# A two-block transformer on one core: the first half gathers all first-table expert rows, then the second table's through sixteen buffers, and norms hold no expert work

**Profiler page.** How to read it: one execution, slowest core, us unless ns; L and a number is a source line. 1 busy time by engine, 2 the same in 40 slices (tenths; PEclk the granted TensorE clock), 3 DMA queues, 4 the chain that set the end, 5 groups by cost and what they waited for, 6 DMA issues and landing times.

```text
span 2728.6 us, 26707 instructions
## 1 busy us (share of the span) xinstructions
PE 2042.1 (75%) x9570; PEld 1436.5 (53%) x9570; DVE 1342.6 (49%) x2958; ACT 416.6 (15%) x1058; POOL 1087.1 (40%) x1089
## 2 busy tenths in 40 slices
PE   8899989999988877987999999988842203333454
PEld 6788778886565666875677765543720000000111
DVE  3201146202423899986654445410588896674100
ACT  2311131001441112112200012331200000000000
POOL 2000002000000454454464544342277767777775
PEclk9899889997968888997899989998875555555688
DMA  6244339542404996998899999786599989999998
GB/s 236 68 149 152 127 101 382 197 151 71 141 32 162 355 347 230 388 372 326 309 402 357 406 366 338 267 279 249 212 395 398 363 331 403 408 398 383 410 409 351
DMA packets 214725, 779.14 MB, mean 286 GB/s; under 512 B 23891, under 2 KB 26515, under 8 KB 213571
## 3 DMA queue, kind: packets, MB, share of 16 engines
q0 software_dynamic: 155136, 564.97, 53.9%
q1 hardware_dynamic: 57272, 207.44, 21.6%
q10 hardware_dynamic: 2187, 5.04, 0.5%
HBM read 770.77 MB, written 6.58 MB: 285 GB/s over the span
## 4 chain that ended last, share of the span: by engine, by line
PE 52%; POOL 15%; DVE 12%; issue 12%; DMA 7%; ACT 2%; ACTq 0%; DVEq 0%; POOLq 0%
PE bank L549 38%; POOL main L491 15%; PE bank L713 5%; DMA main<-in_peer_v,idxT 5%; PE bank L617 2%; PE bank L652 2%; PE bank L668 2%; DMA main<-in_peer_u,idx 2%; PE bank L659 1%; PE bank L625 1%; DVE main L1416 1%; DVE top_i L1370 0%; DVE top_i L1367 0%; PE bank L884 0%; DVE main L1321 0%
## 5 line engine op out<-in xcount | busy, mean ns | idle before, releaser
L549 PE MATMUL bank<-main,ring 128*128 128x256 f32 x4864 | 1081.6, 384 | 26.3 <-DVE main L1571 11.4
L549 PEld LDWEIGHTS bank<-main,ring 128*128 128x128 f32 x4864 | 931.3, 193 | 183.1 <-issue 25.1
L491 POOL DMA_INDIRECT main<-in_peer_u,idx x512 | 537.2, 1049 | 434.0 <-DVE dots L1416 162.5
L713 PE MATMUL bank<-main,score_a 128*32 128x512 f32 x2048 | 346.9, 810 | 447.1 <-DMA main<-in_peer_v,idxT 447.1
L491 POOL DMA_INDIRECT main<-in_peer_v,idxT x512 | 513.6, 1003 | 409.0 <-PE bank L713 271.8
L713 PEld LDWEIGHTS bank<-main,score_a 128*32 128x32 f32 x2048 | 72.0, 132 | 685.0 <-issue 683.9
L1416 DVE CUSTOM_DVE_ANT_0 main<-main 128x1024 f32<-128x1024 f32 x256 | 313.6, 1225 | 128.7 <-DMA main<-in_peer_u,idx 122.9
L1416 DVE CUSTOM_DVE_ANT_0 main<-main,h_a 128x1024 f32<-128x1024 f32 x256 | 313.6, 1225 | 97.0 <-DMA main<-in_peer_u,idx 89.4
L974 ACT ACTIVATE main<-bank 128x256 f32<-128x256 f32 (+4 forms) x346 | 146.4, 438 | 866.5 <-PE bank L549 811.0
L549 PE MATMUL bank<-ring,main 128*128 128x512 f32 (+3 forms) x624 | 238.8, 542 | 1.7 <-DMA ring<-in_w_stream 0.9
L484 POOL DMA_DIRECT2D main<-in_w_ada x48 | 25.3, 533 | 450.3 <-DVE main L1591 450.3
(11 more groups left out here) (218 smaller groups left out, 1329.0 us busy)
## 6 DMA issues: line engine op xcount, KB each, us to landing
ring<-in_w_stream SPq DMA_DIRECT2D x370, 512.0 KB, 4.9
main<-in_w_ada POOLq DMA_DIRECT2D x48, 512.0 KB, 7.2
main<-in_peer_u,idx POOLq DMA_INDIRECT x512, 6.7
main<-in_peer_v,idxT POOLq DMA_INDIRECT x512, 7.4
main<-in_sub_keys SPq DMA_DIRECT2D x2, 1024.0 KB, 10.1
main<-rows_d SPq DMA_DIRECT2D x1, 1536.0 KB, 10.7
main<-in_xT ACTq DMA_DIRECT2D x1, 1024.0 KB, 5.0
main<-in_memT POOLq DMA_DIRECT2D x1, 1024.0 KB, 8.6
```

The source lines that it names most:

```text
L491: gp.indirect_dma_start(rows_buf[:, slot, :], None, table, bass.IndirectOffsetOnAxis(ap=where, axis=0)).then_inc(landed[slot], 16)
L549: ins = pe.matmul(o, lhsT, rhs, **kw)
L713: last = mm(y_bank[half][g * CG:(g + 1) * CG, :], w_wide[:, lo:lo + CG], (v_rows, u_rows)[second][:, slot, half * 512:(half + 1) * 512], s ...
```

**Starting point.**

| | us |
|---|---|
| median of three executions | 2735.01 |
| lowest, highest | 2730.37, 2740.18 |
| profiled execution | 2730.72 |
| its span | 2728.6 |
| PE busy | 2042.1 (75%) |
| VectorE (DVE) busy | 1342.6 (49%) |
| GpSimd (POOL) busy | 1087.1 (40%) |
| ScalarE (ACT) busy | 416.6 (15%) |

**Task.**

```python
def first_block(x, mem, ...):
    ...
    x = x + rmsnorm(ym, g_norm[l, 3])
    hf = rmsnorm(x, g_norm[l, 4])
    yf = jnp.square(jax.nn.relu(hf @ w_up[l])) @ w_down[l]
    x = x + rmsnorm(yf, g_norm[l, 5])

def _peer(h, w_pq, sub_keys, peer_u, peer_v):
    qp = (h @ w_pq).reshape(b, s, PEER_HEADS, 2, PEER_HALF)
    sc = jnp.einsum("bshpd,hpnd->bshpn", qp, sub_keys)
    s1, i1 = lax.top_k(sc[..., 0, :], PEER_TOPK)
    s2, i2 = lax.top_k(sc[..., 1, :], PEER_TOPK)
    ...
    expert = e1 * N_KEYS + e2
    gate = jax.nn.softmax(top_s, axis=-1)
    ...
        u = jnp.take(peer_u, e_c, axis=0)
        a = jnp.einsum("bcd,bchkd->bchk", h_c, u)
        w = g_c * jax.nn.gelu(a)
        vv = jnp.take(peer_v, e_c, axis=0)
        return jnp.einsum("bchk,bchkd->bcd", w, vv)
```

**Modification.** GpSimd's order becomes one list. In the first half all 256 first-table gathers come first, then 200 of the second table alone, through the buffers of both tables (sixteen); 56 gathers instead of 48 are held back for the second half. In the second half the order stays, the held ones starting at the fourth gather. The pace of the first half's work follows: one dot every 2.2 us of the modelled clock, then batches from 30 us after the last dot at 1.9 us a gather. Routing is cut into pieces that are put between dots. On TensorE batches are placed up to 16 us early where a norm waits for VectorE and otherwise up to 6 us late; VectorE and ScalarE place no expert work inside a norm. The memory norm of the start goes between the first matmuls, the norm after the adaptive rows has its sums ahead of them, and the second half's first norm is computed in the first half's `h2` stage.

```diff
-V_HELD = 48
-HELD_FROM, HELD_STEP = 8, 2
+V_HELD = 56
+HELD_FROM, HELD_STEP = 4, 2
...
+def gather_order():
+
+    order = [("u", m) for m in range(HALF_ROWS)] + [("v", m) for m in range(HALF_ROWS - V_HELD)]
+    for m in range(HALF_ROWS):
+        order.append(("u", HALF_ROWS + m))
+        held, off = divmod(m - HELD_FROM, HELD_STEP)
+        if off == 0 and 0 <= held < V_HELD:
+            order.append(("v", HALF_ROWS - V_HELD + held))
+        if m >= V_LAG:
+            order.append(("v", HALF_ROWS + m - V_LAG))
+    return order + [("v", HALF_ROWS + m) for m in range(HALF_ROWS - V_LAG, HALF_ROWS)]
...
 class Pace:
-    HEAD, PAIR, TAIL = 2.3, 3.4, 1.9
+    DOT, BEGIN, ROW = 2.2, 30.0, 1.9
...
-        first = self.mark[0, "pq"] + 12.0
-        return first + self.HEAD * min(n, V_LAG) + self.PAIR * max(n - V_LAG, 0)
+        return self.mark[0, "pq"] + 12.0 + self.DOT * n
...
-        if V_LAG + i < HALF_ROWS:
-            return self.dot(V_LAG + i) + 4.0
-        if i < P:
-            return self.dot(HALF_ROWS - 1) + (V_LAG + i - HALF_ROWS + 1) * self.TAIL + 4.0
-        return self.dot(HALF_ROWS - 1) + 38.0 + (i - P) * self.TAIL
+        return self.dot(HALF_ROWS - 1) + self.BEGIN + self.ROW * i
...
+            EARLY, LATE, _ = 16.0, 6.0, 0.0
             def tick(us):
                 clock[0] += us
                 if experts_now[0] is not None:
-                    experts_now[0].until(clock[0])
+                    experts_now[0].until(clock[0] - LATE)
+            def fill():
+
+                if experts_now[0] is not None:
+                    experts_now[0].until(clock[0] + EARLY)
...
             def spread():
                 norms[0] += 1
+                fill()
                 pe.wait_ge(S["diag_ready"], norms[0])
...
                 linear_tok(hT, 4, 512, first_wait=h_block)
-                linear_fm(hT, 8)
+                if hf == 0:
+                    sums(KB)
+                linear_fm(hT, 4)
+                if hf == 0:
+                    spread()
+                linear_fm(hT, 4)
...
+                    sums(KB)
                     for s in range(2, 6):
+                        if s == 4:
+                            spread()
                         for half in range(2):
                             b = bank()
                             results(mm(b[:, :], ones[:, :], mod[:, s, half * 512:(half + 1) * 512], start=True, stop=True))
...
                 mark("h2")
-                tick(6.0)
+                if hf == 0:
+                    sums(KB, sq=sq_next)
+                clock[0] += 6.0
+                fill()
...
             def spread(sums_out, std=std, rstd=rstd):
                 norms[0] += 1
-                evacuated(sums_out + 1)
+                ve.wait_ge(S["lin_evacuated"], sums_out + 1)
...
-                    route(r0)
-                    yield pace.dot(n0)
-                    route(r0 + 1)
+                    for r in (r0, r0 + 1):
+                        for _ in route(r):
+                            yield pace.dot(n0)
...
-                        if j % TOPK == 8 and n // TOPK + 2 < r0 + TH * HEADS:
-                            route(n // TOPK + 2)
+                        if j % TOPK == 6 and n // TOPK + 2 < r0 + TH * HEADS:
+                            routing = route(n // TOPK + 2)
+                        if j % TOPK >= 6 and routing is not None:
+                            yield pace.dot(n) + 1.3
+                            next(routing, None)
```

More of the change, by code:

```diff
@@ L49, with gather_slots @@
 SEC_W = 1056
[L52 to L63, removed]
+def gather_order():
[8 more added lines that the diff above has]
+    return order + [("v", HALF_ROWS + m) for m in range(HALF_ROWS - V_LAG, HALF_ROWS)]
+GATHERS = gather_order()
+def gather_slots():
+    slots, user, uses = {}, [None] * (U_BUFS + V_BUFS), [0] * (U_BUFS + V_BUFS)
+    for kind, n in GATHERS:
+        alone = n // HALF_ROWS and n % HALF_ROWS >= HALF_ROWS - V_LAG or n < HALF_ROWS - V_HELD
+        if kind == "u":
+            slot = n % U_BUFS
+        elif n < HALF_ROWS and alone:
+            slot = (U_BUFS + n) % (U_BUFS + V_BUFS)
+        elif alone:
+            slot = (n - 2 * HALF_ROWS + V_LAG) % (U_BUFS + V_BUFS)
+        else:
+            slot = U_BUFS + n % V_BUFS
+        uses[slot] += 1
+        slots[kind, n] = slot, uses[slot], user[slot]
+        user[slot] = kind, n
+    return slots
+SLOTS = gather_slots()
 def token_of(n):
@@ L101 @@
          [c for c in range(N_CHUNKS) if not FIRST_CHUNK["kv_mem_k"] <= c < FIRST_CHUNK["q_mem"]]]
-OUTS = (("ss0", 1), ("ss_mem", 1), ("sgu_v", 2), ("pool_c", 4), ("sgu_u", 4), ("v_attn", 2), ("q_attn", 4), ("k_attn", 1), ("sp", 4), ("pooled", 4),
+OUTS = (("ss0", 1), ("sgu_v", 2), ("ss_mem", 1), ("pool_c", 4), ("sgu_u", 4), ("v_attn", 2), ("q_attn", 4), ("k_attn", 1), ("sp", 4), ("pooled", 4),
         ("gate0", 8), ("branch0", 8), ("gate1", 8), ("branch1", 8), ("gate2", 8), ("branch2", 8), ("out", 8), ("ss1", 1),
-        ("kv_mem_k", 4), ("ss2", 1), ("kv_mem_v", 2), ("q_mem", 4), ("o_mem", 8), ("ss3", 2), ("up", 32), ("down", 8), ("ss5", 1), ("mod", 9), ("ss6", 1),
+        ("kv_mem_k", 4), ("ss2", 1), ("kv_mem_v", 2), ("q_mem", 4), ("o_mem", 8), ("ss3", 2), ("up", 32), ("down", 8), ("ss5", 1), ("mod_cols", 1), ("ss6", 1), ("mod_rows", 8),
         ("cq", 5), ("misc", 2), ("ss_latent", 2), ("fox_v", 2), ("uq", 4), ("ukv", 4), ("fox_q", 2), ("fox_k", 2), ("fcum", 1),
-        ("kT", 4), ("qT", 4), ("fkT", 4), ("fqT", 4), ("x_tok", 4), ("o2", 4), ("h2T", 4), ("pq", 32))
-ONCE = ("ss_mem", "kv_mem_k", "kv_mem_v", "mod")
+        ("kT", 4), ("qT", 4), ("fkT", 4), ("fqT", 4), ("x_tok", 4), ("o2", 4), ("ss_next", 1), ("h2T", 4), ("pq", 32))
+ONCE = ("ss0", "ss_mem", "kv_mem_k", "kv_mem_v", "mod_cols", "mod_rows", "ss_next")
 LIN = [{}, {}]
@@ L251, in build @@
         sqT = region(S0, KB, W)
+        sq_next = region(F0 + 2048, KB, W)
         g_sgu_row = region(Z0, 512)
@@ L302, in build @@
         ada_ring = region(V0, ADA_RING, D)
-        u_rows = region(U0, U_BUFS, D)
-        v_rows = region(V0, V_BUFS, D)
+        expert_rows = region(U0, U_BUFS + V_BUFS, D)
         ring = sb("ring", [P, RING, CH])
@@ L334, in sm @@
             return small[:, at[0] - n:at[0]]
-        std, rstd = sm(TH), sm(TH)
+        std, rstd, std_next, rstd_next = sm(TH), sm(TH), sm(TH), sm(TH)
         silu_c, c_now = sm(KB), sm(1)
@@ L391, in build @@
         ada_landed = [sem(f"ada_landed{i}") for i in range(ADA_RING)]
-        u_landed = [sem(f"u_landed{i}") for i in range(U_BUFS)]
-        v_landed = [sem(f"v_landed{i}") for i in range(V_BUFS)]
+        row_landed = [sem(f"row_landed{i}") for i in range(U_BUFS + V_BUFS)]
         block = ctx.enter_context(nc.Block())
@@ L447, in _ @@
                 sp.dma_start(sub_keys, T["sub_keys"]).then_inc(S["sub_in"], 16)
-                weights(hf, o2 + RING - 1, pq)
                 if hf == 0:
@@ L451, in _ @@
                     sp.dma_start(xT, T["xT"][1]).then_inc(S["x_in"], 16)
+                weights(hf, o2 + RING - 1, pq)
                 weights(hf, pq, pq + RING)
@@ L488, in _ @@
             gp.dma_start(rows_d, mod[0:1, 2:5, :].rearrange("p a b -> p (a b)")).then_inc(S["rows_saved"], 16)
[L490 to L494, removed]
-                t, j = n // ROWS_PER_TILE, n % ROWS_PER_TILE
[L497 to L530, removed]
+            def gather(kind, n, table, where):
+                slot, _, user = SLOTS[kind, n]
+                if user is not None and user[0] == "u":
+                    gp.wait_ge(S["u_used"], user[1] + 1)
+                elif user is not None:
+                    gp.wait_ge(S["v_used"], user[1] // N_CG + 1)
+                gp.indirect_dma_start(expert_rows[:, slot, :], None, table,
+                                      bass.IndirectOffsetOnAxis(ap=where, axis=0)).then_inc(row_landed[slot], 16)
@@ new lines, in _ @@
+            for kind, n in GATHERS:
+                t, j = n // ROWS_PER_TILE, n % ROWS_PER_TILE
+                if kind == "u":
+                    if j % TOPK == 0:
+                        gp.wait_ge(S["routed"], n // TOPK + 1)
+                    if n == 0:
+                        gp.wait_ge(S["h2_ready"], TH)
+                        gp.wait_ge(S["rows_saved"], 16)
+                    gather("u", n, T["peer_u"], idx[:, t % 2, j:j + 1])
+                else:
+                    if j == 0:
+                        gp.wait_ge(S["idxT_ready"], t + 1)
+                    tok = token_of(j)
+                    gather("v", n, T["peer_v"], idxT[:, t % 2, tok:tok + 1])
@@ L608, in _, with sums @@
             sq_seen = [0]
-            def sums(nb, first=0):
+            def sums(nb, first=0, sq=sqT):
                 b = bank()
@@ L616, in sums @@
                     for t in range(TH):
-                        last = mm(b[:, t:t + 1], sqT[:, first + k, t * P:(t + 1) * P], ones[:, 0:1],
```

(121 more changed lines are left out.)

9 lines of the change are left out of this document (3 added, 6 removed).

**After the run.** Change in run time: +0.79%.

The changed kernel took 2755.03 us (median of ten executions, 2746.5 to 2760.89), the kernel before 2733.16 us beside it: a ratio of 1.0079, 95% interval 1.0060 to 1.0099. It is slower by about 22 us. The profiled execution took 2753.01 us, its span 2750.9 us.

The account below looks back on a forecast made before the run. TensorE was taken to bound the second half's dense layers, the DMA engines the gathers after them. First list 57 us earlier, less 11 us for eight more held gathers, net 46: 2735 - 46 = 2689 us, range 2652 to 2730.

Parts of the forecast that it names:

- one mean, 1.37 us a gather: Second half's tail: 766.5 us carry 512 gathers and the 48 held ones, 1.37 us each.
- eight gathers more, 11 us: Tail: eight more held gathers lengthen it by 8 x 1.37 = 11 us.
- the full DMA engines as the tail's bound: Second half after its first routed index list: DMA engines nearly full and setting the pace, over 766.5 us.
- The strongest way to the other side: Last third: 200 second-table gathers fill DMA queues, attention-stage weights and batches wait, 57 us saving lost; 2746 us, slower 0.09.
- The earlier first list, 57 us: Second half's first routed index list, dated 1962.07 us before the change, comes 57 us earlier by all savings together.
- batches that move from the up and down layers to the attention stages: Second half's dense layers: about 17 batches leave TensorE-bound layers for stages where TensorE idles 12 to 15%; 15 us net.
- fewer waits for second-table rows: TensorE before the first list: sixteen buffers take away most of 21.1 us of waiting, say 15 us.
- norms without expert work: Norms: most of the 11.0 us of waits for the diagonal and some work behind them go, 15 us.
- 12 at the start: Memory norm goes under matmuls, as do eight adaptive rows and the second half's first norm; less added work about 12 us.
- The step of 17 batches that leave the up and down layers, 31 us: Up and down layers, TensorE-bound: about 17 batches of 1.85 us leave, saving 31 us there.
- The 16 us that the batches were to cost in the attention stages: Attention stages: the moved batches come back there, half counted as hidden, leaving 15 us net of the 31 saved.

**Why the prediction was wrong.**

The forecast was 2689 us, faster by 46; the measured change is slower by 22, from 2733 to 2755 us.

**The main cause.** The forecast priced the tail, from the second half's first gather to the end, by one mean, 1.37 us a gather, and put down only eight gathers more, 11 us. The tail grew by 42.8 us, from 780.8 to 823.6. Up to its last first-table gather GpSimd issues gathers one after another, 0.94 us each with 0.30 us between, and a gather that starts while a dot product runs on VectorE lasts until 0.8 us after the dot's end, up to 1.98 us. Before the change the routing stood in one piece after nine dots of sixteen; 204 of 423 gathers started 1.0 us or more into a dot of 1.23 us, where this costs almost nothing. With the routing cut into pieces between the dots, 123 gathers in place of 40 start between 0.1 and 1.0 us into a dot, and the time that gathers take above 0.94 us rises from 32.7 to 73.0 us. The changed kernel with the second half's routing whole again took 2715.1 us, a ratio to the kernel before of 0.992; the kernel before with only the second half's routing cut took 2765.1 us, 1.010. So the cut costs 28 to 40 us and decides the sign. The failing step was one left out: the forecast read the full DMA engines as the tail's bound, and never asked what the cut pieces do to the engine that issues the gathers. Why the whole routing keeps most gathers near the end of a dot stays open.

The Trainium skill, "SBUF — State Buffer", sections "Who interferes with whom" and "Summary: rules for kernel authors", states that a VectorE instruction with two SBUF inputs contends with a GpSimd instruction that reads SBUF, and that the second one to issue is blocked until the first has finished. The trace agrees where the gather is the second: the dot reads a gathered row and the activations, the gather reads its indices, and every gather that began 0.1 us or more into a dot ended 0.81 to 0.93 us after it. The other way round it shows no longer dot: the 224 dots that began inside a gather took 1.225 us on average, the other 32 took 1.226. With the second half's dots taken over 256 of the 1,024 columns, 0.43 us long in place of 1.23, the time above 0.94 us fell to 13.1 us and the kernel took 2692.3 us.

**The strongest way to the other side** was named as full DMA queues in the last third of the dense layers, which hold up the attention stages, 2746 us. That did not happen: those stages, from the last norm ahead of them to the expert layer's transposes, took 227.5 in place of 246.3 us, at a DMA share of 0.87 in place of 0.73. The time ended on that side for another reason.

**The earlier first list, 57 us.** The forecast had the second half's first index list 57 us earlier: 15 by batches that move from the up and down layers to the attention stages, 15 by fewer waits for second-table rows, 15 by norms without expert work, 12 at the start. The list came 44 us earlier, 1903.8 in place of 1947.5 us; the 1962.07 us that the forecast took for its date is that of the second list, so from the first gather on a gather of the tail takes 780.8 / 560 = 1.39 us, not 1.37. The step of 17 batches that leave the up and down layers, 31 us, was too large: 17 batches ran there before and 8 still did after, so 9 x 1.85 = 17 us, and the layers took 256.1 in place of 273.2 us. The 16 us that the batches were to cost in the attention stages did not come; these took 19 us less. TensorE's waits for second-table rows fell by 11.5 us, from 21.1 to 9.6, where 15 were forecast, and those for the diagonal of the norms from 11.0 to 5.6. But all its waits from 1180 us to the first list fell by 7.5 us only, from 87.3 to 79.8: in the memory attention ScalarE now waits 13.55 us for VectorE, which runs the first half's dots and routing pieces there. The stages just ahead of the up layers even took longer, 140.9 us (from 1190.9 to 1331.8 us) in place of 136.8 (from 1200.7 to 1337.5), though no batch is left in them. At the start, where 12 us were forecast, the first half's first dot ran 6.3 us earlier; the memory norm's sums were to go under matmuls, but they are matmuls and still took 6.10 us of TensorE.

**From list to gather.** The forecast took it that gathers follow the list, as they did before. Half of the gain stopped here: the first gather went out at 1927.3 us, 23.4 us after the list. The sixteen buffers that shorten the waits of the first half put its rows into the buffers of the second half's first-table gathers, and the first of these comes free only when the batch that reads the last row in it, number 46, has run, at 1926.5 us. With 64 gathers held in place of 56 the last user of the first buffer is the same batch, and the first gather waited for it again, to 1929.3 us; with 48 held it is batch 50, and the first gather went out at 1958.4 us, the kernel taking 2769.4 us. That this wait costs the end as much as it lasts was not tried.

**The sum,** by the profiled spans: 20.5 us gained at the first gather and 42.8 lost in the tail make 22.3 us. Of the 42.8, the longer gathers are 40.3 and the eight gathers more 8 x 1.24 = 10; 7 us less idle time between gathers comes off. With the routing left whole in the second half, the rest of the change made the kernel 22 us faster than the kernel before.

**What to carry to other kernels.**

Where one engine issues transfers back to back, its own time for each is a bound beside the transfers' own rate: look at the spread of that time, not at its mean, and at what the other engines were doing when it was long. Cutting a block of work into small pieces between repeated instructions changes which of two engines' instructions meet; if one holds the other up, the uncut order that looked clumsy may have been the cheap one. And when a stage borrows the buffers of the next, the next one starts when the borrowed ones come back, by whatever pace the borrower keeps.

**What the runs showed of the hardware.**

A gather that GpSimd starts 0.1 us or more into a dot product on VectorE, with both operands in the on-chip memory, ends 0.8 us after the dot, so that 0.94 us become up to 1.91; thirteen gathers that started in a product of the routing, 0.69 us long, likewise ended 0.81 us after it. One that starts between such instructions and is already under way when a dot starts takes 0.94 to 0.95 us, and so did the thirteen that started in one of the routing's `FIND_INDEX8` instructions. The DMA share does not show this: in the tail up to the last first-table gather it was 0.97 at 361 GB/s in the changed kernel, and 0.99 at 385 GB/s with the second half's routing whole again.
